# Reading expert weights as whole rows, 2 MB at a time into pairs of ring slots

## The diff under test

Each weight of an expert is now read in two transfers of 2 MB, 512 whole rows each. A transfer fills two neighbouring slots: partition p takes rows 4p to 4p+3 of the block, which lie side by side in HBM as one run of 16 KB. The first slot of a pair holds rows r = 0 and 1 of each partition, the second r = 2 and 3. As the rows lie on other partitions than before, the stationary operands are gathered to match: `paired` picks columns p * 4 + r of a block of 512, a stride of four elements. TensorE computes the two column halves side by side, in two PSUM tiles, and gives each 1 MB slot back after its eight matmuls. The number of matmuls and of bytes is as before.

```diff
+            def load_pair(n, src, more):
+                sp.wait_ge(loads_used, n + 2 + more)
+                first = n % RING
+                dst = ring[:, first:first + 2, :].rearrange("p s b -> p (s b)").rearrange("p (a b) -> p a b", a=4)
+                sp.dma_start(dst, src).then_inc(load_landed[first], 16)
+                sp.sem_inc(load_landed[first + 1], 16)
...
-                        for cb in range(2):
-                            for half in range(2):
-                                load(n, (4, 512), w[bass.ds(e * D + half * 512, 512), cb * 512:cb * 512 + 512]
-                                     .rearrange("(k p) c -> p k c", p=P), e * MOE_LOADS)
-                                n += 1
+                        for half in range(2):
+                            load_pair(n, w[bass.ds(e * D + half * 4 * P, 4 * P), :]
+                                      .rearrange("(p r) c -> p r c", r=4), e * MOE_LOADS)
+                            n += 2
...
+            def paired(rows, k):
+                return rows.rearrange("p (q c r) -> p q r c", r=4, c=P)[:, k // 4, k % 4, :]
...
-                            mm(o, h[:, k * P:(k + 1) * P], chosen[:, NT * s + j, :], j == 0, j == 1,
+                            mm(o, paired(h, k), chosen[:, NT * s + j, :], j == 0, j == 1,
...
-                        o = open_tile(t, more)
-                        for half in range(2):
-                            landed(n + half, e * 16)
-                            w = slot(n + half, 4)
-                            for k in range(4):
-                                kk = 4 * half + k
-                                g = kk % groups
-                                fin = kk == KB - 1
-                                mm(o[m * g:m * g + m, :], x[:, kk, :], w[:, k, :], kk < groups, kk >= KB - groups,
-                                   tile_full[t % 4] if fin else None, done=2 * int(fin), tile_position=(0, m * g))
+                        outs = [open_tile(t + cb, more) for cb in range(2)]
+                        for quarter in range(4):
+                            if quarter % 2 == 0:
+                                landed(n + quarter, e * 16)
+                            w = slot(n + quarter, 2)
+                            for cb in range(2):
+                                for r in range(2):
+                                    kk = 2 * quarter + r
+                                    g = (kk + 2 * cb) % groups
+                                    mm(outs[cb][m * g:m * g + m, :], x[:, kk, :], w[:, r, cb * 512:cb * 512 + 512],
+                                       kk < groups, kk >= KB - groups,
+                                       tile_full[(t + cb) % 4] if kk == KB - 1 else None,
+                                       done=int(cb == 1 and r == 1), tile_position=(0, m * g))
...
-                    for q in range(4):
-                        grouped(t + q, n + 2 * q, taken_v)
+                    for q in range(2):
+                        grouped(t + 2 * q, n + 4 * q, taken_v)
...
-                            mm(o[:, k * P:(k + 1) * P], part[:, (first + k) * P:(first + k + 1) * P], lanes, True, True,
+                            mm(o[:, k * P:(k + 1) * P], paired(part, first + k), lanes, True, True,
...
-                    for q in range(2):
-                        grouped(t + 10 + q, n + 8 + 2 * q, gated_v)
+                    grouped(t + 10, n + 8, gated_v)
```

## The computation

```python
def expert_choice_ffn(h, router_w, w_gate, w_up, w_down):
    B, n, D = h.shape                        # n = 256, D = 1024
    cap = EC_CAPACITY * n // N_EXPERTS       # 32 tokens for each of 16 experts
    aff = jax.nn.softmax((h @ router_w).astype(F32), axis=-1)
    gate, idx = lax.top_k(jnp.swapaxes(aff, 1, 2), cap)
    xe = jax.vmap(lambda hb, ib: hb[ib])(h, idx)
    a = jnp.einsum('becd,edf->becf', xe, w_gate)
    u = jnp.einsum('becd,edf->becf', xe, w_up)
    ye = jnp.einsum('becf,efd->becd', jax.nn.silu(a) * u, w_down) * gate[..., None].astype(h.dtype)
    return jax.vmap(lambda ib, yb: jnp.zeros((n, D), h.dtype).at[ib.reshape(-1)].add(yb.reshape(-1, D)))(idx, ye)
```

## Where the time went without the edit

| | us |
|---|---|
| median of 3 runs | 3257.6 |
| span of the profiled execution | 3254.9 |
| TensorE (PE) busy in the span | 2858.0 (88%) |
| VectorE (DVE) busy in the span | 1404.8 (43%) |
| ScalarE (ACT) busy in the span | 474.2 (15%) |

### One profiled run, no edit

How to read it: one execution, slowest core, us unless ns; L and a number is a source line. 1 busy time by engine, 2 the same in 40 slices (tenths; PEclk the granted TensorE clock), 3 DMA queues, 4 the chain that set the end, 5 groups by cost and what they waited for, 6 DMA issues and landing times.

```text
span 3254.9 us, 37213 instructions
## 1 busy us (share of the span) xinstructions
PE 2858.0 (88%) x14544; PEld 1858.6 (57%) x14544; DVE 1404.8 (43%) x2323; ACT 474.2 (15%) x958; POOL 39.4 (1%) x74
## 2 busy tenths in 40 slices
PE   6998998899999899979999969999997897777775
PEld 6674566677799569955545434555554573323232
DVE  6555331655676347754443432232325443212122
ACT  0001221100100120000000012212121242111111
POOL 1000000000000000000000000000000000000000
PEclk9998999999999999989999969999998997878787
DMA  6876322277555524551122219999997204999997
GB/s 214 291 273 235 111 93 76 95 278 278 183 188 204 207 91 156 194 184 46 42 68 81 86 57 334 384 382 386 383 384 263 89 16 159 387 387 387 387 387 289
DMA packets 397434, 710.56 MB, mean 218 GB/s; under 512 B 11790, under 2 KB 132638, under 8 KB 396697
## 3 DMA queue, kind: packets, MB, share of 16 engines
q1 hardware_dynamic: 388128, 677.42, 58.4%
q0 software_dynamic: 8384, 29.50, 2.8%
q10 hardware_dynamic: 832, 2.40, 0.2%
HBM read 708.13 MB, written 1.15 MB: 218 GB/s over the span
## 4 chain that ended last, share of the span: by engine, by line
PE 73%; DMA 12%; DVE 9%; issue 3%; SPq 2%; ACT 1%; ACTq 0%; DVEq 0%; POOL 0%
PE work L734 60%; PE acc L734 11%; DMA ring<-in_moe_up 7%; SPq L626 2%; DMA ring<-in_moe_down 2%; PE work L750 2%; DMA ring<-in_moe_gate 2%; DMA ring<-in_ffn_w_in 1%; DVE stats L1805 1%; DMA prow<-mod_rows 1%; DMA act_in<-in_cond_cols 1%; DVE rows_x L1784 0%; DVE rows_h L1822 0%; DVE rows_h L1816 0%; DVE stats L1771 0%
## 5 line engine op out<-in xcount | busy, mean ns | idle before, releaser
L734 PE MATMUL work<-ring,scratch 128*64 128x512 f32 (+2 forms) x3200 | 617.9, 659 | 150.7 <-DMA ring<-in_moe_up 56.3
L734 PE MATMUL work<-rows_h_parts,ring_parts 128*128 128x256 f32 x2816 | 523.4, 287 | 19.1 <-DVE cols_x_parts L1652 10.6
L734 PEld LDWEIGHTS work<-ring,scratch 128*64 128x64 f32 (+2 forms) x3200 | 186.6, 132 | 533.1 <-issue 371.0
L734 PEld LDWEIGHTS work<-rows_h_parts,ring_parts 128*128 128x128 f32 x2816 | 449.6, 195 | 34.0 <-issue 33.1
L734 PE MATMUL work<-cols_x_parts,ring_parts 128*128 128x256 f32 x1408 | 403.0, 286 | 0.0
L734 PE MATMUL work<-scratch 128*128 128x256 f32 (+3 forms) x1424 | 312.5, 369 | 10.6 <-ACT scratch L1359 7.2
L1663 DVE TENSOR_TENSOR ring_parts<-ring,ring_parts 128x2048 fp32r<-128x2048 f32 x132 | 302.6, 2292 | 4.5
L734 PE MATMUL work<-cols_x,ring 128*128 128x256 f32 (+1 forms) x896 | 282.9, 478 | 2.9 <-ACT cols_x L1359 2.0
L734 PEld LDWEIGHTS work<-scratch 128*128 128x128 f32 x1424 | 242.8, 193 | 71.6 <-issue 39.8
L734 PEld LDWEIGHTS work<-cols_x_parts,ring_parts 128*128 128x128 f32 x1408 | 275.0, 195 | 0.9
L734 PEld LDWEIGHTS work<-cols_x,ring 128*128 128x128 f32 x896 | 172.9, 194 | 108.1 <-issue 94.1
(11 more groups left out here) (239 smaller groups left out, 2262.4 us busy)
## 6 DMA issues: line engine op xcount, KB each, us to landing
ring<-in_moe_gate SPq DMA_DIRECT2D x128, 1024.0 KB, 9.5
ring<-in_moe_up SPq DMA_DIRECT2D x128, 1024.0 KB, 14.0
ring<-in_moe_down SPq DMA_DIRECT2D x128, 1024.0 KB, 13.1
ring<-in_ffn_w_in SPq DMA_DIRECT2D x88, 1024.0 KB, 5.4
ring<-in_ada_w SPq DMA_DIRECT2D x48, 1024.0 KB, 7.4
ring<-in_ffn_w_out SPq DMA_DIRECT2D x44, 1024.0 KB, 6.9
ring<-in_xa_wkv SPq DMA_DIRECT2D x16, 1024.0 KB, 5.3
ring<-in_da_w_qkv SPq DMA_DIRECT2D x12, 1024.0 KB, 8.1
```

Of the source, the lines that this page charges most:

```text
L734: ins = nc.tensor.matmul(o, lhsT, rhs, start=start, stop=stop, **kw)
```

## A guess before measuring

The prediction took TensorE to bound layer 0 and weight loads layer 1; -34 us (faster loads), +6 (stall) and +1 (tail) summed to -27 us, giving 3230 us, range 3207 to 3270.

## Timing with the edit

Slower: a run takes 0.56% more time than it did.

The kernel became slower: 3276.28 us, the median of 4 runs, against 3258.61 us for the kernel before, also the median of 4, a ratio of 1.0056 (95% interval 1.0042 to 1.007). The span of the profiled execution went from 3254.9 to 3275.8 us.

A forecast was written before the change was run, and what follows sets the result against it.

The forecast's parts named there:

- faster loads in layer 1: Layer 1's expert weight loads: longer runs take 6 to 8% off 488 us at 387 GB/s, about 34 us gained.
- a stall in layer 0: Layer 0, before the first scatter: ScalarE's 0.60 us copy exposed, 0.3 to 0.5 us per expert, 6 us over 16.
- the tail: After the last landing: grows by 1 to 2 us because the last 2 MB wait for each other; 1 us in the sum.
- the strongest way to the other side: Layer 0's lanes matmuls: stride of four doubles their 3.74 us per expert, losing 60 us, about 3290 us; chance one in four.
- A further cost that the prediction saw in layer 1: Layer 1: reusing a column group two matmuls later has a smaller cost, hidden under the loads; no size given.
- different limits: The expert stages: TensorE works 98.32 of 100 us in layer 0; layer 1 waits for weights, queues full at 387 GB/s.

## Looking back

### Why the prediction was wrong

**The main cause.** The change reads whole rows, so that a partition holds four neighbouring rows of a weight. The lanes matmuls, which add the column groups of the gate and up products and turn the result, must therefore take every fourth column of their stationary operand. The step from one of their weight loads to the next doubled: an expert's 32 records went from 3.74 to 7.63 us. In layer 0 TensorE is the limit (98.32 of 100 us busy before and after, with no wait for a load), so the 3.9 us of each expert came out in full, 62.2 us over 16. Layer 1, bound by its loads, gained 43.6 us. With 3.0 us by which layer 0 began later and 0.7 us gained between the loops, that is the 20.9 us between the two profiled spans; between the medians it is 17.7 us. Both directions were run: with only the lanes matmuls made contiguous again, the changed kernel took 3212.55 us (ratio to before 0.9865); with only the stride put into the kernel before, it took 3322.47 us (ratio 1.0196).

**The step that failed.** The prediction added up 34 us gained by faster loads in layer 1, 6 us lost by a stall in layer 0 and 1 us in the tail, and forecast 3230 us, in a range of 3207 to 3270. It named the doubled weight load as the strongest way to the other side, and its price of 60 us was right: the loop of layer 0 took 62.2 us longer. But it put this term at nothing in the sum, at one chance in four, because no row showed a strided load. The range left it out too: it ended at 3270 us, while the prediction's own time with this term was 3290. The trace of the kernel before did show that a slower load would come out one for one, as the weight loads of the lanes matmuls in layer 0 had no idle time (0.0 us beside 11.6 us busy, between 2200 and 2300 us); whether a strided load is slower it could not show. A term that is fully exposed in the stage that TensorE bounds, that turns the sign, and that no row rules out has to lie inside the range.

**The gain in layer 1 was mis-sized, on the low side.** The prediction took 6 to 8% off the time of the loads for the longer runs, 34 us. The rate went from 387 to 429 GB/s; 188.7 MB at these rates take 488 and 440 us, 9.8% or 48 us less. Two lone loads in the kernel before, one in runs of 2 KB and one of 8 KB, had pointed at 12% less queue time, and that proved nearer than the 7% forecast. Of the 48 us, 43.6 were left, because the tail from the last byte to the end of the loop grew: from about 5.5 to 10.4 us, an estimate from windows of half a microsecond, where the prediction had 1 to 2 us more. With the lanes matmuls contiguous it was about 7.7 us, so the stride has about half of the growth. The Trainium skill's page "DMA: Bandwidth & Descriptors", section "Where 436 GB/s comes from", gives 435 GB/s as the ceiling of the ports; the measured 429 GB/s lies just below it. For a load from HBM the same section of the Trainium skill lets the HBM side bind, at about 358 GB/s; the measured 387 and 429 GB/s both lie above that, so here it did not bind.

**The stall before the first scatter was mis-sized, too.** The scatter matmuls spread an expert's output, the down product, over the rows of its tokens. The prediction charged 6 us in layer 0, 0.3 to 0.5 us per expert, for ScalarE's copy of the first half, which it expected the first scatter to wait for; its own numbers, a copy of 0.60 us and halves that end 0.4 us apart, leave 0.2 us. The trace shows none: the scatter follows the down product at once, as it did before (2026.44 us, with no idle time in its row). The ends of the two halves lie further apart than 0.4 us: four records of the second half come after the last of the first, and at 7.09 / 32 us each they take 0.89 us. In this part of the timeline of the changed kernel

```profile
2025.69 0.60 ACT L1489 ACTIVATE scratch<-work 128x512 f32<-128x512 f32 x1 [10.14 <-PE work L743]
2026.31 1.28 ACT L1494 ACT_TABLE_LOAD   x1
...
2026.44 3.72 PE L743 MATMUL work<-scratch 128*128 128x256 f32 x16
2026.55 0.69 DVE L2171 COPY scratch<-work 128x512 f32<-128x512 f32 x1 [7.23 <-PE work L743]
```

ScalarE's copy starts at 2025.69 and ends at 2026.29 us, while the second half's last matmuls still run, and VectorE's copy of the second half starts 0.86 us behind it. In layer 1, where the last four pairs of records go to four different column groups, both copies start within 0.05 us of each other, and the 0.70 us wait does appear:

```profile
2961.20 0.60 ACT L1489 ACTIVATE scratch<-work 128x512 f32<-128x512 f32 x1 [7.54 <-PE work L743]
2961.25 0.69 DVE L2171 COPY scratch<-work 128x512 f32<-128x512 f32 x1 [3.85 <-PE work L743]
...
2961.84 2.43 PE L743 MATMUL work<-scratch 128*128 128x256 f32 x10 [0.70 <-ACT scratch L1489]
```

There the loads are the limit (429 GB/s, with the wait in it) and hide it. A further cost that the prediction saw in layer 1, from taking up a column group again two matmuls later, does not show: 32 records of the down product take 3.64 us before and after.

**What held.** The two stages do have different limits, and faster loads pay in layer 1 alone. The size of the transfers is not what made them faster: with transfers of 2 MB but runs of 2 KB the stream stayed at 387 GB/s and the kernel at 3260.05 us (one run). That leaves the longer runs, which were not tried in transfers of 1 MB.

### What to carry to other kernels

A new layout in memory is paid for where it is read: before longer runs are taken, look which operands must be gathered with a stride to match, and whether those reads stand on the path of the engine that bounds that stage. Where a group of short matmuls shows weight loads without idle time, price a stationary operand of float32 columns 16 bytes apart at twice the load (7.63 against 3.74 us here); where each matmul was long enough to cover the load, with 512 columns, it cost nothing. Two rows to a partition instead of four would give runs of 8 KB and columns 8 bytes apart, at which the 32 matmuls took 3.93 us; that kernel was not run. Judge each stage by its own limit: here one change gained 43.6 us in a stage bound by loads and lost 62.2 us in one bound by TensorE.

### What the runs showed of the hardware

Short matmuls of 128 columns, each with a weight load of 128 float32 columns that lie 16 bytes apart, take twice the time of those with a contiguous load (32 in a row, at the full granted clock: 7.63 against 3.74 us); at 8 bytes apart hardly more (3.93 us). The mean record of one load went from 192 to 328 ns. The Trainium skill's page "SBUF — State Buffer", section "Door 1: The DMA port swizzle", speaks of lines of 16 bytes and wants two hits per line for full bandwidth; the runs agree with that, with two columns to a line at 3.93 us and one at 7.63 us. The same passage counts four fp32 elements as a stride that is free; for TensorE's weight load at that stride the measurement decides, and it was not free. Strides beyond 16 bytes were not tried.

The same stride cost nothing in the gather ahead of layer 0, which picks each expert's tokens and where matmuls of 512 columns cover their weight loads. These are the loads and matmuls of its second stream between 1920 and 1960 us, first before:

```profile
L734 PEld LDWEIGHTS work<-scratch,rows_h 128*128 128x128 f32 x32 | 6.1, 190 | 7.6 <-issue 7.6
...
L734 PE MATMUL work<-scratch,rows_h 128*128 128x512 f32 x32 | 13.9, 593 | 0.0
```

and after:

```profile
L743 PEld LDWEIGHTS work<-scratch,rows_h 128*128 128x128 f32 x32 | 9.9, 308 | 3.9
...
L743 PE MATMUL work<-scratch,rows_h 128*128 128x512 f32 x32 | 13.9, 592 | 0.0
```

Each load went from 190 to 308 ns and used up idle time that was there (7.6 us became 3.9), while the matmuls stayed at 13.9 us.

One core's load stream moved 387 GB/s in runs of 2 KB, whether in transfers of 1 or of 2 MB, and 429 GB/s in runs of 16 KB, in transfers of 2 MB.
